# Even layer of a decoder step: block selection by rows, key rotation inside the stream, attention output picked by a matmul

**Profile.** How to read it: one execution, slowest core, us unless ns; L and a number is a source line. 1 busy time by engine, 2 the same in 40 slices (tenths; PEclk the granted TensorE clock), 3 DMA queues, 4 the chain that set the end, 5 groups by cost and what they waited for, 6 DMA issues and landing times.

```text
span 2999.1 us, 68533 instructions
## 1 busy us (share of the span) xinstructions
PE 2816.2 (94%) x22499; PEld 2652.2 (88%) x22499; DVE 2070.8 (69%) x5790; ACT 1488.2 (50%) x2935; POOL 144.6 (5%) x277
## 2 busy tenths in 40 slices
PE   7999965888999999999999989999899999999997
PEld 6888853547999999999999888887899999999997
DVE  5899988786677776567566656676566777657656
ACT  4454432324577555455454445454467755445444
POOL 0122211321000000000000000000000000000000
PEclk9999987889999999999999999999899999999999
DMA  6799975987455555555555655555455555555554
GB/s 213 269 351 349 355 248 200 332 315 266 167 193 177 187 182 179 181 180 187 177 172 203 210 204 205 203 203 185 155 167 185 180 181 180 181 182 181 188 167 135
DMA packets 181586, 627.93 MB, mean 209 GB/s; under 512 B 19537, under 2 KB 40417, under 8 KB 177105
## 3 DMA queue, kind: packets, MB, share of 16 engines
q1 hardware_dynamic: 135056, 449.74, 43.6%
q0 software_dynamic: 37920, 138.97, 12.8%
q10 hardware_dynamic: 8480, 37.59, 3.5%
HBM read 597.50 MB, written 28.73 MB: 209 GB/s over the span
## 4 chain that ended last, share of the span: by engine, by line
PE 73%; DVE 16%; DMA 4%; issue 3%; ACT 3%; ACTq 0%; DVEq 0%; POOL 0%; POOLq 0%; SPq 0%
PE stream L495 23%; PE stream L496 22%; PE stream L497 22%; DVE kring L1321 5%; DVE wlo L1195 3%; DMA kring<-in_cache_k 2%; PE stream L570 1%; DMA vring<-in_cache_v 1%; PE mix L619 1%; PE mix L717 1%; PE mix L724 1%; PE mix L684 0%; DVE rows L1437 0%; DVE r L1535 0%; DVE QE L1386 0%
## 5 line engine op out<-in xcount | busy, mean ns | idle before, releaser
L852 ACT ACTIVATE whi<-raw 128x512 fp32r<-128x512 f32 (+1 forms) x1640 | 983.7, 619 | 903.7 <-PE stream L497 805.3
L1195 DVE TENSOR_TENSOR wlo<-raw,whi 128x512 fp32r<-128x512 f32 (+1 forms) x1640 | 1062.9, 679 | 514.7 <-ACT whi L852 502.8
L495 PE MATMUL stream<-hB_hi,whi 128*128 128x264 f32 x2816 | 800.2, 284 | 2.5 <-DVE ab L1262 2.5
L496 PE MATMUL stream<-hB_lo,whi 128*128 128x264 f32 x2816 | 798.5, 284 | 0.0
L497 PE MATMUL stream<-hB_hi,wlo 128*128 128x264 f32 x2816 | 798.0, 283 | 0.0
L495 PE MATMUL stream<-hA_hi,whi 128*128 128x264 f32 x2464 | 718.2, 291 | 46.2 <-DVE wlo L1195 22.8
L496 PE MATMUL stream<-hA_lo,whi 128*128 128x264 f32 x2464 | 705.4, 286 | 9.7 <-issue 9.7
L497 PE MATMUL stream<-hA_hi,wlo 128*128 128x264 f32 x2464 | 704.3, 286 | 0.0
L495 PEld LDWEIGHTS stream<-hA_hi,whi 128*128 128x128 f32 x2464 | 470.7, 191 | 72.4 <-DVE wlo L1195 33.8
L495 PEld LDWEIGHTS stream<-hB_hi,whi 128*128 128x128 f32 x2816 | 531.0, 189 | 3.0 <-DVE wlo L1195 2.9
L496 PEld LDWEIGHTS stream<-hB_lo,whi 128*128 128x128 f32 x2816 | 531.4, 189 | 0.1
(11 more groups left out here) (305 smaller groups left out, 2746.6 us busy)
## 6 DMA issues: line engine op xcount, KB each, us to landing
raw<-in_w_f_in SPq DMA_DIRECT2D x352, 512.0 KB, 3.2
kring<-in_cache_k POOLq DMA_DIRECT2D x128, 512.0 KB, 6.3
raw<-in_w_f_o SPq DMA_DIRECT2D x128, 512.0 KB, 3.2
raw<-in_w_odd_in SPq DMA_DIRECT2D x128, 512.0 KB, 4.0
raw<-in_w_even_in SPq DMA_DIRECT2D x112, 512.0 KB, 6.2
vring<-in_cache_v POOLq DMA_DIRECT2D x92, 512.0 KB, 6.1
raw<-in_w_f_o SPq DMA_DIRECT2D x64, 384.0 KB, 3.5
v_spare<-in_cache_v POOLq DMA_DIRECT2D x36, 512.0 KB, 6.3
```

Of the source, the lines that this page charges most:

```text
L495: mm(bank, hi, p.src[0][:, kt, :], start=first, stop=False)
L496: mm(bank, hi, p.src[1][:, kt, :], start=False, stop=False)
L852: A(whi[:, 4 * j + k, 0:n], raw[:, 4 * j + k, 0:n], ACT.Copy).then_inc(hi_done, 1)
L1195: v.tensor_tensor(wlo[:, 4 * j + k, 0:n], raw[:, 4 * j + k, 0:n], whi[:, 4 * j + k, 0:n].bitcast(F32), ALU.subtract).then_inc(lo_done, 1)
```

**Old kernel.**

- median of 3 runs: 3005.08 us
- profiled execution, own time: 3000.7 us
- its span in the profile: 2999.1 us
- TensorE busy: 2816.2 us (94%)
- VectorE busy: 2070.8 us (69%)
- ScalarE busy: 1488.2 us (50%)
- chain that ended last: TensorE 73%, VectorE 16%, DMA 4%, issue 3%, ScalarE 3%
- 427 to 490 us: TensorE, VectorE, ScalarE busy: 21.49, 45.44, 13.65 us of 63
- 427 to 490 us: mean granted TensorE clock: 0.59
- 100 to 200 us: TensorE, VectorE busy, data moved: 96.60, 94.76 us, 352 GB/s

**Computes.**

```python
def even_mix(h, pos, w_in, w_out, gn, lb, s0, attn):
    z = h @ w_in
    qa, fa, ia, ga, qb, kb, vb = jnp.split(z, ...)
    logf = jnp.logaddexp(jnp.log(lbh), jnp.log1p(-lbh) + jax.nn.log_sigmoid(heads(fa, H_A)))
    ka, va = -jnp.expm1(logf), jax.nn.silu(heads(ia, H_A))
    oa, S = gla_scan(heads(qa, H_A), ka, va, logf, s0)             # 8 heads of 128
    oa = head_rms_norm(oa, gn) * jax.nn.sigmoid(ga)
    qb, kb = rope(qb, ...), rope(kb, ...)
    ob = attn(qb, kb, vb)
    return jnp.concatenate([oa, ob], axis=-1) @ w_out, S, kb, vb

def moba_sample(q, k, v, cache_k, cache_v, li, page_table):        # 8 samples, 2048 past positions in 16 pages
    kmean = jnp.mean(k_past.reshape(DB, n_full, MOBA_BLOCK, H, D), axis=2)   # 8 blocks of two pages
    gate = jnp.einsum('bthd,bjhd->bthj', q, kmean)
    _, idx = lax.top_k(gate, 3)                                    # 3 blocks for each sample and head
    k_sel, v_sel = gather_blocks(cache_k, ..., idx), gather_blocks(cache_v, ..., idx)
    p = jax.nn.softmax(jnp.concatenate([s_sel, s_own], axis=-1) * scale, axis=-1)
    return p_sel @ v_sel + p_own @ v
```

**Change tried.**

- The order of the groups of the projection is changed: queries and keys of the attention first, then the gates of the recurrence, the attention's values last. The keys' rotation is put into the first two samples' part of the stream, one rotation for each tile. The two gate activations (Silu, Sigmoid) are put into the part of the sixth sample.
- `S` is laid out page, sample, head. The gate sums come out as 64 rows (sample and head) by 8 blocks; the ranking is done on these rows, and a matmul spreads the resulting bias to the 128 partitions.
- The pieces of the first head's gates are put between the steps of the selection. The division by the sum of exponents is moved to the end of the heads.
- The level and reset constants are loaded before the stream's end; the key and value outputs are issued after the first value pages.
- The attention output of a sample is copied out by ScalarE as a whole (`om`), and two matmuls with masks (`pick`) take its diagonal blocks, in place of four masked VectorE copies and eight one-column matmuls.

```diff
-Z_QB, Z_KB, Z_VB, Z_QA, Z_FA, Z_IA, Z_GA = (HEADS * n for n in range(7))
+Z_QB, Z_KB, Z_GA, Z_IA, Z_FA, Z_QA, Z_VB = (HEADS * n for n in range(7))
+GROUPS = (0, 1, 6, 5, 4, 3, 2)
...
-            S = se("S", [P, DEC, PAGES, HEADS])
+            S = se("S", [P, PAGES, DEC, HEADS])
# TensorE
             def value_columns(b):
...
-                for h in range(HEADS):
-                    ins = mm(m[5][:, SEQ + h:SEQ + h + 1], om[:, h * P:(h + 1) * P], ones[32:40, 0:1], start=(h == 0), stop=(h == HEADS - 1),
-                             skip_group_check=True)
+                for k in range(2):
+                    ins = mm(m[5][:, SEQ:SEQ + HEADS], om[:, k * P:(k + 1) * P], pick[:, k, :], start=(k == 0), stop=(k == 1))
...
             def hgrn_head(h):
-                value_pages(h, 0, 2)
+                if h:
+                    value_pages(h, 0, 2)
...
-                value_pages(h, 2, 6)
+                value_pages(h, 2 if h else 0, 6)
...
-            with pe.Fori(0, 7) as b:
+            def sample_tiles(b, keys):
                 for c in range(3):
                     for j in range(2):
-                        stream_tile(E_IN, b * 3 + (5 + c), j, whole=2 * c + j in WHOLE)
+                        t = (b * 3 + (5 + c)) * 2 + j
+                        swap = {0: lambda t=t: swap_halves(t - 2)} if keys and Z_KB <= t - 2 < Z_KB + HEADS else {}
+                        stream_tile(E_IN, b * 3 + (5 + c), j, whole=2 * c + j in WHOLE, between=swap)
...
+            for b in range(2):
+                sample_tiles(b, True)
+            with pe.Fori(2, 7) as b:
+                sample_tiles(b, False)
             stream(E_IN, 26, 28)
-            for h in range(HEADS):
-                swap_halves(Z_KB + h)
...
-            for k in range(2):
-                ins = mm(m[1][:, :], ones[:, :], Sv[:, :, :, k, :], start=(k == 0), stop=(k == 1))
+            for g in range(PAGES):
+                ins = mm(m[1][0:64, g // 2:g // 2 + 1], S[:, g, :, :].rearrange("p b h -> p (b h)"), ones[:, 0:1], ...)
             ins.then_inc(SP_.sem, SP_.one("gates"))
+            pe.wait_ge(SV.sem, SV.at("dropd"))
+            mm(m[2][:, :], ones[0:64, :], dropd[:, :, :], start=True, stop=True).then_inc(SP_.sem, SP_.one("drop"))
...
-            pe.wait_ge(SV.sem, SV.at("tsum"))
-            mm(m[4][:, 0:64], ones[:, :], mxt[:, :, :], start=True, stop=True).then_inc(SP_.sem, SP_.one("den"))
-            pe.wait_ge(SV.sem, SV.before(1))
+            pe.wait_ge(SV.sem, SV.at("oshift"))
             for h in range(HEADS):
                 hgrn_head(h)
# ScalarE
             def hgrn_head(h):
...
                 if more:
                     hgrn_gates(h + 1, 2)
+                act.wait_ge(v_used, PAGES * (h + 1))
...
+                A(om[:, :], st[0][:, 0:2 * P], ACT.Copy).then_inc(om_ready, 1)
+                if more:
                     take_weights(h + 1)
...
+                        if (b, c, j) == (5, 1, 0):
+                            act.wait_ge(tile_free, Z_IA + HEADS)
+                            A(ze[:, Z_IA:Z_IA + HEADS, :], ze[:, Z_IA:Z_IA + HEADS, :], ACT.Silu).then_inc(gates_squashed, 1)
+                        if (b, c, j) == (5, 2, 0):
+                            A(ze[:, Z_GA:Z_GA + HEADS, :], ze[:, Z_GA:Z_GA + HEADS, :], ACT.Sigmoid).then_inc(gates_squashed, 1)
...
             nc.scalar.preload_act_table_set("natural_log_exp_and_others")
-            act.wait_ge(unit_used, 4 * ZE)
             act.wait_ge(k_used, PAGES * DEC)
             act.wait_ge(gates_squashed, 2)
+            hgrn_gates(0, 0)
             act.wait_ge(SP_.sem, SP_.at("own"))
             A(own[:, :, :], m[0][:, 0:64].rearrange("p (h b) -> p b h", h=HEADS), ACT.Copy).then_inc(SA.sem, SA.one("own"))
-            act.wait_ge(SP_.sem, SP_.at("gates"))
-            A(G[:, :, :, :].rearrange("p b j h -> p (b j h)"), m[1][:, :], ACT.Copy).then_inc(SA.sem, SA.one("G"))
-            hgrn_gates(0, 0)
             hgrn_gates(0, 1)
+            hgrn_gates(0, 2)
             act.wait_ge(SV.sem, SV.at("oshift"))
             A(S[:, :, :, :], S[:, :, :, :], ACT.Exp, scale=P ** -0.5).then_inc(SA.sem, SA.one("exp"))
# VectorE
             def hgrn_head(h):
...
-                dve.wait_ge(v_used, PAGES * (h + 1))
-                if h:
-                    dve.wait_ge(o8_ready, h)
-                for j in range(4):
-                    v.tensor_tensor(om[:, j * 2 * P:(j + 1) * 2 * P], st[0][32 * j:32 * j + 8, 0:2 * P], blk[32 * j:32 * j + 8, :], ALU.mult)
+                else:
+                    sample_shares()
...
             def select_blocks():
-                v.memset(cmp[:, :, :, :], 0.0)
-                v.memset(rank[:, :, :, :], 0.0)
-                for i in range(BLOCKS):          # 7 + 7 compares and 7 + 7 adds of 128 x 64 to 448
...
-                v.tensor_scalar(cmp[:, :, :, :], rank[:, :, :, :], float(TOPK), -1.0, ALU.is_lt, ALU.add)
-                v.tensor_scalar(cmp[:, :, :, :], cmp[:, :, :, :], BIG, None, ALU.mult)
-                hgrn_gates(0, 0)
+                v.tensor_copy(G[:, :], m[1][0:64, 0:BLOCKS])
+                v.tensor_tensor(over[:, :, :], other, this, ALU.is_gt)
+                v.tensor_tensor(tie[:, :, :], other, this, ALU.is_equal)
+                v.tensor_tensor(tie[:, :, :], tie[:, :, :], before_[:, :, :], ALU.mult)
+                v.tensor_tensor(over[:, :, :], over[:, :, :], tie[:, :, :], ALU.add)
+                v.tensor_reduce(rank[:, :], over[:, :, :], AX_X, ALU.add)
+                v.tensor_scalar(drop[:, :], rank[:, :], float(TOPK), -BIG, ALU.is_ge, ALU.mult)
+                v.tensor_tensor(dropd[:, :, :], ident[0:64, None, 0:64].to_broadcast([64, BLOCKS, 64]),
+                                drop[:, :, None].to_broadcast([64, BLOCKS, 64]), ALU.mult)
+                dve.wait_ge(hc_landed, 32)
+                hgrn_gates(0, 1)
                 v.tensor_tensor(Sv, Sv, kb, ALU.add)
                 v.tensor_reduce(mxt[:, :, :], ..., AX_X, ALU.max)
-                hgrn_gates(0, 1)
+                hgrn_gates(0, 2)
...
                 v.tensor_tensor(S[:, :, :, :], S[:, :, :, :], mxa..., ALU.subtract)
-                hgrn_gates(0, 2)
+                hgrn_gates(0, 3)
+                dve.wait_ge(blk_landed, 32)
+                v.memset(st[0][:, 0:2 * P], 0.0).then_inc(bank_cleared, 1)
+                for k in range(2):
+                    v.tensor_scalar(pick[:, k, :], eyeq[:, :], blk[:, k * P:k * P + 1], None, ALU.mult).then_inc(pick_ready, 1)
                 dve.wait_ge(SA.sem, SA.at("oexp"))
                 v.tensor_reduce(mxt[:, :, :], ..., AX_X, ALU.add).then_inc(SV.sem, SV.one("tsum"))
+            def sample_shares():
                 dve.wait_ge(SP_.sem, SP_.at("den"))
...
                 v.reciprocal(own[:, :, :], mxa[:, :, :]).then_inc(SV.sem, SV.one("rden"))
-                v.tensor_tensor(S[:, :, :, :], S[:, :, :, :], own..., ALU.mult)
-                v.tensor_tensor(po[:, :, :], po[:, :, :], own[:, :, :], ALU.mult)
...
                     evac(E_IN, b * 3 + (4 + n // 2), n % 2)
+                    t = 6 * b + HEADS + n
+                    if Z_KB <= t - 2 < Z_KB + HEADS:
+                        rope(t - 2)
                     for _ in range(k):
                         score_page(b, g)
...
-            for h in range(HEADS):
-                rope(Z_KB + h)
-            v.tensor_copy(vs[:, :, :], ze[:, Z_VB:Z_VB + HEADS, SEQ:TOK]).then_inc(SV.sem, SV.one("vs"))
             dve.wait_ge(unit_used, 4 * ZE)
-            dve.wait_ge(hc_landed, 48)
-            dve.wait_ge(gates_squashed, 2)
+            dve.wait_ge(lo_done, 4 * ZE)
+            hgrn_gates(0, 0)
             select_blocks()
# GpSimd
-            pool.wait_ge(tile_free, ZE)
-            pool.wait_ge(RV.sem, RV.before(2 * HEADS))
-            pool.dma_start(kT_out, ze[:, Z_KB:Z_KB + HEADS, :]).then_inc(kv_stored, 16)
-            pool.dma_start(vT_out, ze[:, Z_VB:Z_VB + HEADS, :]).then_inc(kv_stored, 16)
-            pool.wait_ge(unit_used, 4 * ZE)
-            pool.wait_ge(lo_done, 4 * ZE)
             pool.wait_ge(k_used, PAGES * DEC)
             pool.wait_ge(q_copied, DEC)
             pool.dma_start(reset[:, :], c_reset).then_inc(hc_landed, 16)
-            pool.dma_start(blk[:, :], c_blk).then_inc(hc_landed, 16)
             pool.dma_start(levm[:, :, :], c_level).then_inc(hc_landed, 16)
+            pool.wait_ge(tile_free, ZE)
...
+            pool.dma_start(blk[:, :], c_blk).then_inc(blk_landed, 16)
+            pool.dma_start(eyeq[:, :], c_eye4).then_inc(blk_landed, 16)
             for n in range(PAGES * DEC):
+                if n == VSLOTS:
+                    pool.dma_start(kT_out, ze[:, Z_KB:Z_KB + HEADS, :]).then_inc(kv_stored, 16)
+                    pool.dma_start(vT_out, ze[:, Z_VB:Z_VB + HEADS, :]).then_inc(kv_stored, 16)
```

(126 more changed lines are left out.)

23 lines of the change are left out of this document (10 added, 13 removed).

**Forecast.** The prediction took the 51 us serial hand-over between stream and first head as the bound where the change acts. Its terms, -31 + 9 - 6 + 2 = -26 us, gave 2979 us, range 2964 to 2991.

**Outcome.** Run time went down by 1.0%.

The changed kernel takes 2975.39 us (median of 4 runs, 2972.85 to 2978.49), the kernel before 3004.76 us beside it (4 runs, 3002.82 to 3005.39): a ratio of 0.990, 95% interval 0.9886 to 0.9914. The profiled execution took 2975.31 us.

What follows compares the result with a forecast made beforehand.

Steps and rivals of the forecast that it cites:

- each term of the sum: Whole kernel: -31 us hand-over, +9 us rotations in the stream, -6 us output copies, +2 us key and value outputs.
- The first head starts some 20 us after the projection instead of 51: 31 us saved.: Hand-over from projection to first head: rotation leaves, constants load early, ranking uses 64 rows; 31 us saved.
- VectorE is nearly full in the cache stream: I charge 9 us for the rotations there.: Cache stream: VectorE waits only 4.2 us in 100 us, so eight rotations of some 10 us cost 9 us.
- At most 1 us a head is won, 6 us for eight heads, and 2 us lost to the key and value outputs.: Heads: one ScalarE copy replaces masked copies, 6 us saved; outputs colliding with the first head's pages cost 2 us.
- The way to be slower: Stream and heads: upset stream rhythm costs 30 us, late value pages 3 us a head; about 3024 us, slower at 0.02.

**Why the prediction was right.**

The forecast was 2979 us; 2975.39 us was measured. The main cause of the gain is the serial hand-over between the projection stream and the first head. From the last projection copies to the first head's level matmuls (its matmuls on VectorE's product of the queries with the level factors, `QE`) it fell from 54.95 to 19.88 us in the two traces. With the old selection put back and the rest of the change kept (ranking in all 128 partitions, constants loaded late and awaited first, scaling of the scores before the first head) it took 44.4 us instead of 19.7 us, and the kernel 2991.09 us instead of 2971.81 us beside it: 19.3 of the 36.2 us that the change gained in that comparison. The mechanism was as forecast, and each term of the sum came out within 3 us.

- **"The first head starts some 20 us after the projection instead of 51: 31 us saved."** Right. The two estimates in it were 11 us for gate sums, ranking and spread bias, and 9 us from there to the shifted scores; they took 8.7 us (435.3 to 444.02 us) and 8.6 us (444.02 to 452.65 us). Counted as the forecast did, from the last copies' end to the first head's first matmul, 17.5 us are left of 50.9 us (435.3 to 452.83 us): 33.3 us saved. The 35.1 us between 54.95 and 19.88 us divide into the rotation that left (11.1 us, by the kernel with the rotations alone put back behind the stream, whose hand-over took 31.0 us), the way to the biased scores (16.1 us) and the way from there to the level matmuls (7.9 us); the last part holds two value pages, 1.9 us, which the changed kernel only reads later. With the wide ranking alone put back the hand-over grew by 8.6 us, and all of it reached the output projection's start, at 697.81 instead of 690.35 us although the stream had ended 1.7 us earlier. The early constants, the gates between the steps and the moved division were not tried one by one.
- **"VectorE is nearly full in the cache stream: I charge 9 us for the rotations there."** Right, with a spread. From the first to the last projection copies the stream took 6.4 us more than before in the profiled run, and 7.8 to 11.8 us more in five other kernels with the rotations in it; with the rotations put back behind it, 385.3 us against 385.74 us before. In the profiled run the copies had fallen 9.9 us further behind by the 22nd of 56, and part of that was caught up later. So the move gives up most of what it wins: with the rotations behind the stream the output projection started at 690.82 us, against 690.35 us. That trace is of the fastest of four runs; by the medians (2981.66 us against 2975.39 and 2971.81 us) the move may be worth 6 to 10 us, with ranges that overlap.
- **"At most 1 us a head is won, 6 us for eight heads, and 2 us lost to the key and value outputs."** The way in which a sample's attention output is picked was to save 6 us and the outputs to cost 2 us, 4 us won together. Counted from the first head's first matmul, as the forecast did, the heads are 2.7 us shorter (3.7 us in the second trace of the changed kernel), and counted from the level matmuls 1.2 us (2.2 us). The pick itself holds: with the four masked copies and eight one-column matmuls put back the heads, from the level matmuls on, took 243.5 us instead of 235.85 us, so it is worth 7.7 us. What the forecast sized too small is the loss beside it. With the old selection, and the pick kept, the heads took 230.1 us, 7 us less than before the change. Against that kernel the changed one needs 2.7 us more in the first head (25.6 against 22.9 us from the level matmuls to the next head's `QE`), 1.9 us more in the last (35.7 against 33.8 us from its `QE` to the output projection) and 1.2 us more in the six between. Its first head has two value pages behind the level matmuls instead of ahead of them, and the outputs beside its pages; its last has the moved reciprocal and product. Its granted clock is also lower there: 0.88 against 0.95 in the first head, 0.84 against 0.91 in the last. Which of these costs how much was not tried apart.
- **The way to be slower**, rotations and activations upsetting the stream by 30 us and pages adding 3 us a head, did not come. The two activations, Silu and Sigmoid, run from 316.8 to 332.3 us; from the 40th copy, which falls in that time, to the last the stream falls back by 1.1 us (from 8.5 to 9.6 us behind the copies before the change). TensorE's waits for value pages rose from 5.2 to 10.6 us in all eight heads together, not by 24 us.

The chip's noise is of the size of the smaller terms: the profiled pair differs by 25.4 us in span, the medians by 29.4 us. Of the former 3.2 us were lost at the start, where ScalarE waited 9.5 us instead of 7.5 us for the first weights; a second trace of the changed kernel has no such loss. So how near the sum came to the time is in part luck.

**What to carry over.**

A serial stretch in which every engine waits for the next is worth most of its length. With the wide ranking put back, all of the 8.6 us came out at the end; with the whole old selection put back, 19.9 of 24.7 us did. What is moved into a stage where the receiving engine is full is mostly paid elsewhere, as the rotations were. So move work out of such a stretch only towards an engine with idle time, and make the rest shorter by its number of instructions and its elements, as with eight short instructions on 64 rows (and one matmul that spreads the result) in place of some thirty on 128 partitions. When a pause of TensorE is followed by slow matmuls, look at the granted clock before shortening anything else.

**What the runs showed of the hardware.**

TensorE's clock cost the heads more than the change won there. In each head TensorE waits for the level scores, which VectorE makes: 25.5 us in eight heads, against 21.3 us before the change. In the changed kernel's second head TensorE was idle from 488.1 us to 492.7 us; the granted clock was 1.00 up to 490.5 us, 0.76 in the next 1.5 us and 0.50 (1.2 of 2.4 GHz) when the matmuls came, and the four state updates took 3.78 us where they take 1.98 us at the full clock. Four matmuls without use, 2.85 us in each head, kept it up and made the stretch from level matmuls to output projection 15.1 us shorter (220.7 against 235.85 us, at a mean granted clock of 0.96 against 0.86), though TensorE had more to do; the kernel took 2965.86 us, against 2975.39 and 2971.81 us. The page "TensorE: Matmul & The Clock Gate" of the Trainium skill says under "What's actually happening" that the low clock is the resting state and that activity releases it; the run with the filled waits agrees with its 0.96 against 0.86.

Short VectorE instructions pay mostly a fixed cost: with the wide ranking put back, a compare of 128x64 took 0.22 us and one of 128x448 0.63 us, so seven times the elements cost under three times the time. The page "VectorE: DVE Perf Modes" of the Trainium skill gives, in its section "The TRN2 errata" on SBUF-source operations, (N+151)/0.96 for the time of an fp32 tensor_tensor add of N elements, in ns, and says that it holds at 512 and 2048 elements. An estimate by it is 224 ns for 64 elements and 624 ns for 448, and the rows agree, though they are compares and shorter.
